# Shared memory regions between the parts of a hybrid decoder block, and a new order in its conformer part

**Profile.** The page is one execution under the profiler, slowest core; times in us unless marked ns, Lnnn a source line. Parts: engine busy times, 40 slices in busy tenths (PEclk is TensorE's granted clock), DMA queues, the critical chain, the costliest instruction groups (busy, mean ns, idle before and its releaser), DMA issues.

```text
span 1723.4 us, 23760 instructions; the slowest of 8 cores (1700.2 to 1723.4 us)
## 1 busy us (share of the span) xinstructions
PE 1412.4 (82%) x8238; PEld 671.7 (39%) x8390; DVE 786.3 (46%) x1016; ACT 569.5 (33%) x916; POOL 269.1 (16%) x197
## 2 busy tenths in 40 slices
PE   2888898888864379795956759998999999999984
PEld 0344444544443233242422225443444444444431
DVE  4155447878668332313231315454344443334446
ACT  1555455666662212313130213544311111110143
POOL 1255425342334000000010027000000000000000
PEclk9999999999986589897987879999999999999987
DMA  9512201200008497343587268000404132121014
GB/s 172 122 50 74 74 29 46 87 13 38 19 14 110 97 189 176 88 130 96 141 149 157 93 224 168 1 0 1 74 3 72 18 56 34 23 37 19 1 50 146
DMA packets 96962, 133.18 MB, mean 77 GB/s; under 512 B 10064, under 2 KB 64464, under 8 KB 95184
## 3 DMA queue, kind: packets, MB, share of 16 engines
q1 hardware_dynamic: 56496, 92.31, 18.1%
q0 software_dynamic: 40352, 39.36, 15.5%
HBM read 140.52 MB, written 30.47 MB: 99 GB/s over the span
## 4 chain that ended last, share of the span: by engine, by line
PE 66%; DVE 8%; DMA 8%; ACT 8%; issue 7%; SPq 1%; POOL 1%; DVEq 0%; ACTq 0%; POOLq 0%
PE PS L71 65%; ACT L77 2%; DMA sb_R<-hT_s 1%; SPq L95 1%; DVE sb_y L80 1%; DMA u_s<-sb_us 1%; DMA xr_s<-sb_xp 1%; DVE sb_Sst L80 1%; ACT sb_E L77 1%; DMA sb_xt<-xT_prev 1%; POOL sb_hx L80 1%; PE PS L74 1%; DVE sb_t L80 1%; DMA sb_R<-yT_s 1%; DVE sb_x_res L86 1%
## 5 line engine op out<-in xcount | busy, mean ns | idle before, releaser
L71 PE MATMUL PS<-sb_R 128*128 128x512 bf16 (+2 forms) x2505 | 547.7, 366 | 70.8 <-DMA sb_R<-hT_s 30.7
L71 PEld LDWEIGHTS PS<-sb_R 128*128 128x128 bf16 x2576 | 233.6, 99 | 348.5 <-issue 113.0
L71 PE MATMUL PS<-sb_hx,sb_R 128*128 128x512 bf16 x1630 | 363.4, 379 | 2.2 <-DVE sb_R L80 0.4
L71 PEld LDWEIGHTS PS<-sb_hx,sb_R 128*128 128x128 bf16 x1664 | 162.7, 98 | 197.1 <-issue 1.1
L80 DVE TENSOR_TENSOR sb_x_res<-sb_x_res,PS 128x512 f32<-128x512 f32 x224 | 151.8, 687 | 56.0 <-PE PS L71 54.9
L77 ACT ACTIVATE sb_sg<-PS 128x512 bf16<-128x512 f32 x88 | 52.5, 597 | 367.5 <-PE PS L71 364.5
L80 DVE TENSOR_TENSOR sb_R<-PS,sb_sg 128x512 bf16<-128x512 f32 x88 | 60.7, 691 | 236.7 <-PE PS L71 230.5
L71 PE MATMUL PS<-sb_R,sb_Wob 128*128 128x512 bf16 x505 | 125.1, 405 | 30.1 <-DMA sb_R<-yT_s 26.3
L77 ACT ACT_TABLE_LOAD x63 | 80.8, 1283 | 102.2 <-PE PS L71 51.2
L71 PE MATMUL PS<-sb_pre,sb_diag 128*128 128x512 bf16 x343 | 92.6, 392 | 10.1 <-ACT sb_xbcT L77 8.8
L80 POOL TENSOR_TENSOR sb_xw<-sb_xdt,sb_ex 128x1024 bf16<-128x1024 bf16 x31 | 67.3, 2170 | 200.6 <-DVE sb_xdt L80 200.6
(11 more groups left out here) (130 smaller groups left out, 1475.9 us busy)
## 6 DMA issues: line engine op xcount, KB each, us to landing
sb_u<-u_s SPq DMA_DIRECT2D x128, 135.0 KB, 3.7
sb_xt<-xT_prev SPq DMA_DIRECT2D x8, 1024.0 KB, 6.8
sb_xt<-xT_own SPq DMA_DIRECT2D x8, 1024.0 KB, 6.5
sb_xp<-xT_own SPq DMA_DIRECT2D x32, 256.0 KB, 3.1
xr_s<-sb_xp SPq DMA_DIRECT2D x32, 256.0 KB, 2.4
sb_x_res<-xr_s SPq DMA_DIRECT2D x4, 2048.0 KB, 16.9
outT<-sb_x_res SPq DMA_DIRECT2D x16, 512.0 KB, 3.1
hT_s<-sb_R SPq DMA_DIRECT2D x5, 1024.0 KB, 10.2
```

What stands on the lines that cost most here:

```text
L71: return Quiet() if self.e is None else self.e.matmul(out=out, lhsT=lhsT, rhs=rhs, start=start, stop=stop)
```

**Starting point.**

| | before |
|---|---|
| median of 3 runs | 1721.74 us (1720.91 to 1802.58) |
| profiled execution | 1725.16 us |
| its span, slowest core (the cores: 1700.2 to 1723.4) | 1723.4 us |
| busy: PE / DVE / ACT / POOL | 1412.4 / 786.3 / 569.5 / 269.1 us |
| PEld (weight loads, beside PE) | 671.7 us |
| mean granted TensorE clock of that core | 0.920 |
| chain of work that ended last | PE 66%, DVE 8%, DMA 8%, ACT 8%, issue 7% |

**Computes.**

```python
h = rmsnorm(x, norm_mix_g); proj = h @ w_in              # 1024 -> 4624
z, xbc, dt_raw, glu = split(proj)
xbc = silu(causal_depthwise_conv(xbc, width 4))          # SSD head group
y = ssd_chunked(...) + D * xh; y = rmsnorm(y * silu(z))  # 16 heads, chunks of 128
a, g = split(glu); u = a * sigmoid(g)                    # conformer head group
u = silu(layernorm(causal_depthwise_conv(u, width 31)))
x = x + concat(y, u) @ w_out                             # 2048 -> 1024
q = rmsnorm(x) @ w_q; k, v = split(rmsnorm(mem) @ w_kv)  # 4 heads of 256, 256 memory tokens
x = x + softmax(q k^T / 16) v @ w_o
hf = rmsnorm(x); x = x + (silu(hf @ w_gate) * (hf @ w_up)) @ w_down   # hidden 2816
return rmsnorm(x)
```

**Change tried.** Four regions (RA, RB, RK, RS) are allocated for the whole kernel beside R0 and R2, and tiles of the different parts are laid into them, each placed where the tile that it overlies is dead. So work of a later part can run in an earlier one:

- The GLU of the first tile and of its 32-token halo runs in SSD steps 29 to 32, two channel blocks a step. The block matrices of the convolution taps (diag) are made by GpSimd there, not by VectorE.
- The SSD exponents of heads 8 to 15 go to PSUM banks 4 and 5; before, both halves used banks 2 and 3.
- A conformer tile goes in the order convolution, GLU of the next tile, output projection; VectorE and ScalarE run LayerNorm beside the GLU. Before, the three were interleaved by channel block.
- Keys and values, the norm of the first x tile and its q are in the conformer part. V is copied by ScalarE, not by VectorE. The loads of wq, wo, x_res and the first FFN weights are issued there too.
- The output weights are loaded in four column parts, not in two row halves. The FFN weights have other places, and aT has its own.

```diff
...
+    RA = alloc(top, "RA", [128, 20516], BF16)
+    RB = alloc(top, "RB", [128, 8192], BF16)
+    RK = alloc(top, "RK", [128, 4096], BF16)
+    RS = alloc(top, "RS", [128, 2, MT], F32)
+    hh = alloc(top, "hh", [128, 8, 32], BF16)
     Wa = R0[:].rearrange("p (k n) -> p k n", k=8)
     Wag = R0[:, 0:16384].rearrange("p (k n) -> p k n", k=8)
     wkv = Wag
+    hT2 = [R2[:, 4096 * i:4096 * (i + 1)].rearrange("p (k n) -> p k n", k=8) for i in range(2)]
+    sgm = [RS[:, i, :] for i in range(2)]
+    u4 = RA[:, 0:17280].rearrange("p (c g n) -> p c g n", c=8, g=4)
+    us = [RA[:, 17280 + 512 * i:17792 + 512 * i] for i in range(4)]
+    diag = RB[:].rearrange("p (c q g n) -> p c q g n", c=8, q=8, g=4)
...
+    wq = RA[:, 0:8192].rearrange("p (k n) -> p k n", k=8)
+    wo = R0[:, 0:8192].rearrange("p (k n) -> p k n", k=8)
+    x_res = [RA[:, 8192:16384].bitcast(F32).rearrange("p (c n) -> p c n", c=8),
+             R2[:, 0:8192].bitcast(F32).rearrange("p (c n) -> p c n", c=8),
+             alloc(m3, "x_res2", [128, 8, MT], F32)[:], alloc(m3, "x_res3", [128, 8, MT], F32)[:]]
+    KT = RK[:, 0:2048].rearrange("p (k n) -> p k n", k=8)
+    V = RK[:, 2048:4096].rearrange("p (m n) -> p m n", m=2)
...
     rden = ring(m3, "rden", 2, [128, MT], F32)
-    rst = ring(m3, "rst", 2, [128, MT], F32)
+    rst = [RS[:, i, :] for i in range(2)]
     sg = ring(m3, "sg", 2, [128, MT], BF16)
-    aT = [R0[:, 12288 + 2048 * i:14336 + 2048 * i].rearrange("p (k n) -> p k n", k=4) for i in range(2)]
-    def wslot(i, at):
-        return (R0 if i == 0 else R2)[:, at:at + 4096]
-    wg = [wslot(i, 0).rearrange("p (k n) -> p k n", k=8) for i in range(2)]
-    wu = [wslot(i, 4096).rearrange("p (k n) -> p k n", k=8) for i in range(2)]
-    wd = [wslot(i, 8192).rearrange("p (k n) -> p k n", k=4) for i in range(2)]
+    aT = ring(m3, "aT", 2, [128, 4, MT], BF16)
+    wg = [R0[:, 8192:12288].rearrange("p (k n) -> p k n", k=8), RA[:, 0:4096].rearrange("p (k n) -> p k n", k=8)]
+    wu = [R0[:, 12288:16384].rearrange("p (k n) -> p k n", k=8), RA[:, 4096:8192].rearrange("p (k n) -> p k n", k=8)]
+    wd = [R0[:, 16384:20480].rearrange("p (k n) -> p k n", k=4), R0[:, 0:4096].rearrange("p (k n) -> p k n", k=4)]
...
-    OUT_AT = {0: [], 1: [], 2: [0], 3: [1], 4: [2, 3], 5: [4], 6: [5, 6], 7: [7]}
+    GLU_AT = {29: (0, 1), 30: (2, 3), 31: (4, 5), 32: (6, 7)}
...
+            first = 2 + 2 * r
+            pe.wait_ge(*banks.take(first, s_Ee, g, r))
+            pe.wait_ge(*banks.take(first + 1, s_Ee, g, r))
             for h in range(8):
-                o = pb(2 + h // 4)[:, (h % 4) * 128:(h % 4 + 1) * 128]
+                o = pb(first + h // 4)[:, (h % 4) * 128:(h % 4 + 1) * 128]
...
+            for c in GLU_AT.get(g, ()):
+                pe_glu(pe, -1, c)
+                pe_glu(pe, 0, c)
...
+    def pe_glu(pe, m, c):
+        gl = glu_ring(m)
+        h = hT2[m % 2] if m >= 0 else hh
+        n = MT if m >= 0 else 32
+        bg = gl.next("g", m, c)
+        pe.wait_ge(*l_wgl[c // 2].at())
+        if m >= 0:
+            pe.wait_ge(*l_h2[m % 2].at(m))
+        else:
+            pe.wait_ge(*l_hh.at())
+        pe.wait_ge(*banks.take(bg, s_sgm, m, c))
+        for kc in range(8):
+            ins = pe.matmul(pb(bg)[:, 0:n], Wag[:, kc, D + c * 128:D + (c + 1) * 128], h[:, kc, :], kc == 0, kc == 7)
+        ins.then_inc(*s_gg.inc(m, c))
+        ba = gl.next("a", m, c)
+        pe.wait_ge(*l_wa[c // 2].at())
+        pe.wait_ge(*banks.take(ba, s_u, m, c))
+        for kc in range(8):
+            ins = pe.matmul(pb(ba)[:, 0:n], Wag[:, kc, c * 128:(c + 1) * 128], h[:, kc, :], kc == 0, kc == 7)
+        ins.then_inc(*s_ga.inc(m, c))
...
+        for m in range(4):
+            if m == 3:
+                for c in range(8):
+                    pe_norm_sum(pe, ("mem", 0), c, memT[:, c, :], s_msq, MEM)
+            for c in range(8):
+                conv(m, c)
+                if c:
+                    sums(m, c - 1)
+            sums(m, 7)
+            if m < 3:
+                for c in range(8):
+                    pe_glu(pe, m + 1, c)
+            else:
+                pe_keys(pe)
+            for oc in range(8):
+                out(m, oc)
+                if m == 3 and oc >= 4:
+                    for c in (2 * oc - 8, 2 * oc - 7):
+                        pe_norm_sum(pe, ("xa", 0), c, hx[0][:, c, :], s_xsq, MT)
+    def pe_norm_sum(pe, key, c, src, sig_sq, n):
+        b = norm_bank(key)
+        if c == 0:
+            pe.wait_ge(*banks.take(b, s_nln, *key))
+        pe.wait_ge(*sig_sq.at(key[1], c))
+        pe.matmul(pb(b)[:, 0:n], ones_bf[:], src, c == 0, c == 7).then_inc(*s_nsum.inc(*key, c))
+    def pe_keys(pe):
         for c in range(8):
-            glu(-1, c)
-            glu(0, c)
-        for m in range(5):
-            for c in range(8):
-                if m < 3:
-                    glu(m + 1, c)
-                if m < 4:
-                    conv(m, c)
-                    if c:
-                        sums(m, c - 1)
-                if m:
-                    for oc in OUT_AT[c]:
...
-                pe_norm_sum(pe, ("xa", m), c, hx[m][:, c, :], s_xsq, MT)
-        xsum(0)
-        for c in range(8):
-            b = dn.next("k", c)
+            b = gl.next("k", c)
             pe.wait_ge(*l_wkv[c // 4].at())
             pe.wait_ge(*s_mul.at("mem", 0, 7))
             pe.wait_ge(*banks.take(b, s_KT, c))
             for kc in range(8):
                 ins = pe.matmul(pb(b)[:, 0:MEM], wkv[:, kc, c * 128:(c + 1) * 128], memT[:, kc, :], kc == 0, kc == 7)
             ins.then_inc(*s_kmm.inc(c))
-        xsum(1)
...
+    def pe_q(pe, m, c):
+        b = dn.next("q", m, c)
+        pe.wait_ge(*l_wq[c // 4].at())
+        pe.wait_ge(*s_mul.at("xa", m, 7))
+        pe.wait_ge(*banks.take(b, s_q, m, c))
+        for kc in range(8):
+            ins = pe.matmul(pb(b), wq[:, kc, c * 128:(c + 1) * 128], hx[m][:, kc, :], kc == 0, kc == 7)
+        ins.then_inc(*s_qmm.inc(m, c))
+    def pe_xa(pe):
+        def xsum(m):
+            for c in range(8):
+                pe_norm_sum(pe, ("xa", m), c, hx[m][:, c, :], s_xsq, MT)
...
             ins.then_inc(*s_wom.inc(m, oc))
-        for c in range(8):
-            qproj(0, c)
+        xsum(1)
...
+    def act_tanh(act, m, c):
+        i = u_seq[m, c]
+        n = MT if m >= 0 else 32
+        act.wait_ge(*s_gg.at(m, c))
+        if i >= 2:
+            act.wait_ge(*s_u.at(*u_list[i - 2]))
+        act.activation(out=sgm[i % 2][:, 0:n], in_=pb(glu_ring(m).at("g", m, c))[:, 0:n], func=AF.Tanh, scale=0.5).then_inc(*s_sgm.inc(m, c))
...
+        for m in range(4):
+            if m == 3:
+                act_norm(act, ("mem", 0), MEM)
             for c in range(8):
-                act.wait_ge(*s_t1.at(m, c, 1))
-                act.activation(out=unT[:, c, :], in_=t1[c % 2][:], func=AF.Silu, scale=fv[:, c, 1:2], bias=fv[:, c, 2:3]).then_inc(*s_un.inc(m, c))
-        for c in range(8):
...
+            ln_rstd(m)
             for c in range(8):
                 if m < 3:
-                    tanh(m + 1, c)
-                if m < 4:
-                    conv_bias(m, c)
-                if m and c == 0:
...
+    def dve_glu(dve, m, c):
+        i = u_seq[m, c]
+        n = MT if m >= 0 else 32
+        dve.wait_ge(*s_sgm.at(m, c))
+        dve.wait_ge(*s_ga.at(m, c))
+        if i >= 4:
+            dve.wait_ge(*t_us[i % 4].at("u", i - 4))
+        else:
+            dve.wait_ge(*s_conv.at(7, 11))
+        dve.scalar_tensor_tensor(out=us[i % 4][:, 0:n], in0=sgm[i % 2][:, 0:n], scalar=1.0, in1=pb(glu_ring(m).at("a", m, c))[:, 0:n], op0=ALU.add, op1=ALU.mult).then_inc(*s_u.inc(m, c))
...
+        for m in range(4):
+            if m == 3:
+                for c in range(8):
+                    dve_mul(dve, ("mem", 0), c, memT[:, c, :], memx[:, c, :], 1, MEM)
+            for c in range(8):
+                square(m, c)
+            moments(m)
+            ln_sub(m, 0)
+            for c in range(8):
+                if c < 7:
+                    ln_sub(m, c + 1)
+                if m < 3:
+                    dve_glu(dve, m + 1, c)
+                ln_mul(m, c)
+            for oc in range(8):
+                out(m, oc)
         for c in range(8):
-            glu(-1, c)
-            glu(0, c)
-            make_diag(c)
...
-        for m in range(5):
-            if m:
-                moments(m - 1)
-            for c in range(8):
-                if m < 3:
-                    glu(m + 1, c)
-                if m < 4:
-                    square(m, c)
-                if m and c == 0:
-                    ln(m - 1)
-                if m:
-                    for oc in OUT_AT[c]:
-                        out(m - 1, oc)
+            dve_norm(dve, 0, c)
     def dve_mul(dve, key, c, dst, src, gain, n):
...
+        def make_diag(c):
+            pool.wait_ge(*s_ymm.at(27))
+            pool.wait_ge(*s_fwh.at())
```

(197 more changed lines are left out.)

181 lines of the change are left out of this document (54 added, 127 removed).

**Effect.** Faster: a run takes 1.3% less time than it did.

| | before | with the change |
|---|---|---|
| profiled execution | 1725.16 us | 1700.25 us |
| its span, slowest core | 1723.4 us | 1698.7 us |
| median of the runs | 1727.14 us of 4 | 1785.73 us of 4 |
| ratio to before, 95% interval | | 0.9874 (0.9824 to 0.9923) |

The kernel is 1.3% faster, some 22 us, where 118 were forecast. The time is that of the slowest core, and the cores of one run lie 7 to 35 us apart. So a second measure is given beside it, the mean of the eight cores' spans: 1712.8 us before and 1693.9 with the change, and single runs lie within 4 us of such a mean.

What follows compares the result with a forecast made beforehand. TensorE should set the time but is kept waiting: 120 us idle, 33 moved and 16 of clock make 169; charges of 15, 10, 10, 6 and 15 leave 113, plus 5 is 118 less: 1604 us, range 1580 to 1640.

Steps and rivals of the forecast that it cites:

- TensorE's waits between the end of the SSD part and the attention: From 583 to 1065 us, TensorE idles 120 us in six listed stretches; the change takes most of that away.
- The norm of the first x tile: In the conformer part, before the first x tile's q: a charge of 10 us against the gain.
- The squares of the second tile: Squares of x for the second tile, still started after the SSD part's end: a charge of 10 us.
- its norm: Norm of the second x tile: a charge of 6 us against the gain.
- 15 us charged for GLU in them: First tile's GLU, 33 us, moves into the last SSD steps, where TensorE is busy 7.0 of 18 us: costs 15.
- 5 us credited to the exponents in four banks: In the SSD steps, splitting the exponents over four PSUM banks gives back about 5 us.
- The term for the last LayerNorm and the keys: Last LayerNorm behind the shorter keys, at the conformer part's end: a share, not sized alone, of about 15 us charged.
- a lump of 15 us: One charge for the last LayerNorm behind the keys, four GLU buffers while output weights load, and the key weights.
- 16 us for a full clock: Between SSD part and attention: about 16 us that the same matmuls lose to the low clock, counted as gain.
- The strongest way to the other side: Late GLU weights and halo hold up four SSD steps by 25 us each, traffic starves conv and projection: about 1730 us.

**Why the prediction was wrong: a short buffer ring and SSD steps with no room.**

**The direction was right, the size was not.** A gain of 118 us was forecast, to 1604 us, and the kernel went from 1725.16 to 1700.25 us in the profiled executions (ratio 0.9874, 0.9824 to 0.9923).

**What held.** TensorE's waits between the end of the SSD part and attention were named as the prize, 120 us of idle. GLU of the next tile does hide LayerNorm: for the first 158 us of the new conformer part TensorE is busy for 155.3 us, at a granted clock of 0.98. Attention and the FFN kept their time: from the q of the second tile to the end it is 660 us, where it was 657. Three small terms came out near their size. The norm of the first x tile was charged at 10 us, and TensorE waits 8.5 before that q once the x buffers are mended. The squares of the second tile were charged at 10 and take 9.5; its norm was charged at 6, and the wait is 9.1.

**The main cause of the shortfall, absent from the sum: the x buffers of the output projection.** A projection block takes TensorE 3.45 us. Before, convolution and GLU blocks stood between them, so that VectorE's additions came mostly 9.3 us apart and the store of a block (2.4 us) and the load of the next x (3.1 us) fitted in between. The new order runs eight projection blocks back to back, with four x buffers, and SyncE sends store, wait, load, one after the other, so each block needs a whole store on that queue. Already with quick transfers additions 5 to 8 come 4 us apart. While the key, q and FFN weights load, single stores take 8 to 22 us, and the additions then hold up VectorE's list: TensorE waited 16.7 us for squares in the last convolution and 28.1 us before the first q. With eight x buffers, loaded ahead, the kernel took 1656.17 us in its profiled execution, 44 us less (35 by the ratios, 0.9673 against 0.9874; 40 by the mean of the cores), and these waits were 0 and 8.5 us. The stores beside the key weights were as slow there, about 20 us, so it was not the slow transfers alone. With four buffers and only the order of issue mended it took 1682.62 us, about half of that gain. The Trainium skill, "DMA: Bandwidth & Descriptors", section "Rules for kernel authors", says that transfers issued from different engines run on the same 16 DMA engines and interleave; the trace agrees, the x stores on SyncE's queue going from 3.2 us to 10 to 12 us while GpSimd's weight loads were under way.

**Two terms for the SSD steps were mis-sized: 15 us charged for GLU in them, 48 measured; 5 us credited to the exponents in four banks, some 11 measured.** The forecast read that TensorE was busy 7.0 of 18 us in a step and put 8 us of GLU into the rest. From y_diag of step 29 to the end of the part it was 62.9 us before and 111.1 with the change (48 us more, and 46 to 48 on the other cores). The steps from 17 to 29, without GLU, took 229 us instead of 240; that the split exponents did this is likely, but no run took them out alone. So the SSD part ended some 35 us later, at about 618 us and not at 583, where 10 were forecast: 25 us short. The free time was not slack: TensorE works in order, and its next state and exponent matmuls are on the chain with VectorE, which was already busy 15.2 of 18 us. The 48 us are about what the GLU costs by itself: 33 us of blocks, 9 more because the first of the two blocks in each step took 5.4 to 6.5 us instead of 3.6, in stretches at a granted clock of 0.67 to 0.75, and 10.3 us for the first block's weights. Moving the whole tile behind the steps gave 1702 to 1709 us: the overlap hides at most 9 of the 33 us of GLU.

**The term for the last LayerNorm and the keys was mis-sized.** It was part of a lump of 15 us; this wait alone took 23.2. The keys and values have 16 us of TensorE work to put beside 27 us of LayerNorm, and they stopped after four blocks, since ScalarE frees their four PSUM banks only after its eight LayerNorm blocks. With the key copies interleaved the projection started 10 us sooner after the first key matmul, and the mean of the cores fell by 10 us. The slowest core, which is the time, took 1693 to 1697 us, 3 to 7 us less.

**The account of the missing 96 us:** 35 to 44 for the x buffers, 25 for the SSD steps, and 8 to 10 for the keys, which leaves some 20 to 30. With eight buffers the trace shows 6.6 us before the first convolution and 6.4 us for the squares of memory that the forecast had not counted; it also credited 16 us for a full clock, while the clock in the stretches with waits stayed at 0.61 to 0.70. These were not separated by a run.

**The strongest way to the other side** was that late weights would hold up each of four SSD steps by 25 us. They held up one, by 10.3 us; the steps were lengthened by 8 to 19 us. Conv and projection were not starved up to 783 us (155.3 of 158 us busy), but from there on the slow transfers did cost time, through the x buffers.

**What to carry to other kernels.**

When blocks that were spread out are packed together, recompute every buffer ring behind them for the new rate: with n buffers, a store plus a load must land within n blocks, and at the latency that the heaviest neighbouring loads give (here up to 22 us, not 3). Do not let a queue wait for its own store before it has issued the next one, for then each block costs a whole store on the queue. An engine's idle share in a step is not room for work if it issues in order and its next instruction is on the chain; read the chain, place the block where it waits longest, and count on the lower clock. When the time is that of the slowest core, look at the other cores too: interleaving the key copies won 10 us at its place and in the mean of the cores, and 3 to 7 in the time.

**What the runs showed of the hardware that was not expected.**

- VectorE's bf16 operations with both inputs in SBUF took 2.92 us instead of 1.21 us when they stood beside tensor operations of GpSimd, of 2.3 us each. The Trainium skill, "SBUF — State Buffer", section "SBUF: two separate sides", says that VectorE and GpSimd share a port pair under an exclusive lock, which a VectorE operation with two SBUF inputs needs against a GpSimd operation that reads SBUF, and that the loser blocks for the whole instruction; the trace agrees: an operation that began 0.5 us into one of GpSimd's took 1.7 us longer, about what was left of it. The same shows in the last LayerNorm: while GpSimd squared x, a block came every 3.9 us instead of every 2.3.
- ScalarE loaded a table of 1.28 us before the tanh of the GLU and again before the next Ln and Exp in each SSD step, at 546.20 and 562.44 us, for instance. TensorE waited 1.56 us for the first, since the next block needs the bank that tanh frees.
- The granted clock fell with the waits: 0.98 from 625 to 783 us, 0.92 from 783 to 881 us, 0.63 from 903 to 930 us. Where eight x buffers had taken the waits away it was 0.98 up to 881 us.
